# Mean squares of q and k from rounded and remaining parts instead of whole float32 products, in a one-core decoder layer

## The chip, the cores and the metric

The kernel runs on one core of a Trainium2 chip. The metric is the device time of one execution in microseconds (us). All matrices are float32. Their products are made on TensorE (PE). VectorE (DVE) and ScalarE (ACT) do the elementwise work, SyncE (SP) issues nearly all transfers.

## The reference

One decoder layer for 512 tokens of width 1024: an input projection, attention in 8 pairs of heads (4 "moba" pairs, 4 "differential" pairs), an output projection and a SwiGLU feed-forward network. The part that the change touches is the RMS norm of every head's q and k ahead of the attention:

```python
def rms_norm(x, gain):
    xf = x.astype(jnp.float32)
    xf = xf * lax.rsqrt(jnp.mean(xf * xf, axis=-1, keepdims=True) + RMS_EPS)
    return (xf * gain.astype(jnp.float32)).astype(x.dtype)
...
        mq = rms_norm(mq.reshape(B, S, MOBA_HEADS, HEAD_DIM), moba_q_norm[l]).transpose(0, 2, 1, 3)
        mk = rms_norm(mk.reshape(B, S, MOBA_HEADS, HEAD_DIM), moba_k_norm[l]).transpose(0, 2, 1, 3)
...
        dq = rms_norm(dq.reshape(B, S, DIFF_HEADS, 2, HEAD_DIM), diff_q_norm[l]).transpose(0, 2, 3, 1, 4)
        dk = rms_norm(dk.reshape(B, S, DIFF_HEADS, 2, HEAD_DIM), diff_k_norm[l]).transpose(0, 2, 3, 1, 4)
```

The mean runs over the 64 entries of a head (HEAD_DIM), for 512 tokens, two heads in a pair, q and k.

## The kernel before

**Products in parts.** Large float32 products are made of `fp32r` operands. ACT copies an operand to the rounded type (the high part), DVE subtracts that from the operand (the low part), and PE makes three products: high by high, high by low, low by high (`product`, L1484 to L1486). `fill(n)` on PE makes n such triples of the projection of the next pair, 24 for each pair (3 tiles of weights for q, k and v, 8 triples each). They are put by hand between the steps of the attention of the present pair, so that PE has work while DVE and ACT are busy.

**The order.** Every engine has its own list of steps, written out by hand: pair 0, then a loop over pairs 1 to 3, then pair 4, a loop over pairs 5 and 6, then pair 7. Engines wait for each other by counting semaphores alone.

**One pair.** For the pair t in work and the pair t+1 in preparation, the steps that matter here are:

- ACT `q_evac`/`k_evac` (function `evacuate`): the projected q or k lies in PSUM with the 64 dimensions of two heads on partitions and 512 tokens along the row. ACT writes its square (`q_squared`, `k_squared`, L591) and its product with the gain (`q_gained`, `k_gained`, L594). SP then rotates the halves by DMA.
- PE `mean_squares(t+1)` (L1516): for each of 4 blocks of 128 tokens the block of squares is the stationary operand (128x128), and two columns `IND` holding 1/64 for the first or the second head are the moving one. All is whole float32, 4 products for q and 4 for k, results in 16 columns of PSUM bank 7.
- DVE `q_rope`, `scales` (a reciprocal square root in 9 steps on those 16 columns, L925 to L943, then a copy `k_rstd_spread`, L979), `k_rope`; PE `spread_k` turns that copy (L1524); DVE `k_norm` writes `k_ready` (L1016). `scores` (L1548) and `turn_v` (L1533) of the next pair wait for `k_ready`.
- PE `turn_p(t, n)` (L1561) transposes the n-th block row of probabilities into bank 4 or 5, after DVE's `norm` (L1041 to L1050); ACT `pt_copy(t, n)` (L630) copies it out to `probsT`. In a moba pair each of the two maps a = 0, 1 has a bank of its own, 4 + a, for every n: `turn_p(t, 3)` writes the banks that `pt_copy(t, 2)` reads, and so waits for it:

```python
                    if from_(t, 1) or qt >= 1:
                        pe.wait_ge(pt_ev, n - 2)
                    bank = 4 + (a if moba else qt % 2)
```

  In a differential pair there is one map, and the two banks alternate.
- ACT `exps` (L620) waits for the maximum from DVE `maxima` (L1025 to L1031). `scores(t, n)` waits for the exponentials of the n-1-th row. DVE `mix_lo` (L1070) of the pair before waits for ACT `mix_hi` (L650). DVE `project_lo` (L950) makes the low part of a tile of weights.

Of the kernel before, what the change touches and what calls it, by code (L numbers as in the profile page):

```python
# [131 lines left out]
def build(nc, x, wt, vec, gain2, lams, ident_in, mask_in, cos_in, sin_in, out):  # L132
    with ExitStack() as ctx:
# [63 lines left out]
        SQK, _ = place("k_squared", [P, SEQ], F32, r2 + 18 * KB)  # L197
        KBC, _ = place("k_rstd_spread", [P, TT, 2, HEAD], F32, r2 + 20 * KB)
# [90 lines left out]
        v_ev = sem("v_evacuated")  # L289
        q_rot = sem("q_rotated_in")  # L290
# [252 lines left out]
        def _(act):  # L543
# [40 lines left out]
            def evacuate(p, j, bank, SQ, G, ev, col, evs, o_used):  # L584

                act.wait_ge(w_used, p * 3 + (j + 1))
                if from_(p, 1):
                    act.wait_ge(ms_s, p)
                if o_used:
                    act.wait_ge(o_sq, p - (MOBA_PAIRS + 1))  # L590
                nc.scalar.activation(SQ[:], ps[:, bank], ACT.Square).then_inc(ev, 1)  # L591
                if from_(p, 1):
                    act.wait_ge(evs, p * 3)
                nc.scalar.activation(G[:], ps[:, bank], ACT.Copy, scale=VEC[:, bass.ds(p + col, 1)]).then_inc(ev, 1)  # L594

            def q_evac(p, o_used):
                evacuate(p, 0, 0, SQQ, QG, q_ev, Q_GAIN, q_step, o_used)

            def k_evac(p, o_used):
                evacuate(p, 1, 1, SQK, KG, k_ev, K_GAIN, k_step, o_used)  # L600
# [63 lines left out]
            act.wait_ge(small_in, 16)  # L664
            for k in range(KT):
                act.wait_ge(x_turned, k + 1)
                nc.scalar.activation(H1[:, k, 0], ps[:, k], ACT.Copy, scale=VEC[:, k:k + 1]).then_inc(hh, 1)
# [243 lines left out]
        def _(dve):  # L911
# [58 lines left out]

            def scales(p):
# [136 lines left out]
            project_lo(0, 3)  # L1108
            dve.wait_ge(rope_in, 32)
            q_rope(0)  # L1110
            scales(0)
# [15 lines left out]
            project_lo(1, 3)  # L1127
            norm(0, 3, True)
            q_rope(1)
# [6 lines left out]
            with dve.Fori(1, MOBA_PAIRS) as t:  # L1136
# [9 lines left out]
                project_lo(t + 1, 3)  # L1146
                norm(t, 3, True)
                q_rope(t + 1)
# [15 lines left out]
            norm(4, 3, False)  # L1164
            project_lo(5, 3)
            q_rope(5)
# [5 lines left out]
            with dve.Fori(MOBA_PAIRS + 1, PAIRS - 1) as t:  # L1172
# [11 lines left out]
                mix_lo(t - 1, False)  # L1184
                project_lo(t + 1, 3)
                q_rope(t + 1)
# [294 lines left out]
        def _(pe):  # L1481
# [26 lines left out]
            def mean_squares(p):  # L1508

                pe.wait_ge(k_ev, p * 2 + 1)  # L1510
                if from_(p, 1):
                    pe.wait_ge(vf_s, p)
                for j, SQ in enumerate((SQQ, SQK)):
                    for tt in range(TT):
                        c = 2 * (TT * j + tt)
                        ins = nc.tensor.matmul(ps[:, 7, c:c + 2], SQ[:, tt * P:(tt + 1) * P], IND, start=True, stop=True,  # L1516
                                               skip_group_check=True)
                ins.then_inc(ms_s, 1)
# [113 lines left out]
            for n in range(12, 18):  # L1632
                project(0, n)
            mean_squares(0)
            for n in range(18, 24):
                project(0, n)
# [47 lines left out]
            turn_p(0, 3, True)  # L1684
            mean_squares(1)
            fill(2)
# [4 lines left out]
            with pe.Fori(1, MOBA_PAIRS) as t:  # L1691
# [40 lines left out]
            fill(1)  # L1732
            mean_squares(5)
            turn_p(4, 3, False)
            fill(5)
# [4 lines left out]
            with pe.Fori(MOBA_PAIRS + 1, PAIRS - 1) as t:  # L1740
# [18 lines left out]
                fill(1)  # L1759
                mean_squares(t + 1)  # L1760
                turn_p(t, 3, False)
                fill(5)
# [231 lines left out]
```

## Time and profile before

| | before |
|---|---|
| median of 3 runs | 617.97 us (617.85 to 619.09) |
| the profiled execution | 617.75 us, of which its span from first to last instruction is 615.9 us |
| granted TensorE clock | 1.000 of full speed |
| PE busy | 599.6 us, 97% of the span |
| DVE busy | 476.8 us, 77% |
| ACT busy | 312.5 us, 51% |

The attention of the eight pairs lies between about 31 and 250 us of the span. The profile gives for every instruction its start and length; an instruction of PE starts before the one ahead of it has left the array, so that what one costs is the distance between two starts, not its length. "Idle before" is the time in which the engine had nothing in work, with the instruction that ended it.

### The profile page before, as it was taken

What the parts mean: (1) busy time and instruction counts of PE and PEld (TensorE: products, weight loads), DVE (VectorE), ACT (ScalarE), POOL (GpSimd) and SP (SyncE); (2) the same over time, 40 slices, a digit from 0 to 9 for tenths busy, and PEclk for the clock granted to TensorE, in tenths of its full rate; (3) what the DMA queues carried; (4) which work ended last, traced back from release to release, by engine and by line L of the source; (5) the groups of instructions that cost most, each with busy time, mean ns of one, the idle gap of its engine ahead of it and who ended that gap; (6) DMA issues with size and microseconds to landing.
All of it is one profiled execution on the core that took longest, in us unless ns stands there. A gap on an engine that the chain in (4) does not pass through costs nothing.

```text
span 615.9 us, 10356 instructions
## 1 busy us (share of the span) xinstructions
PE 599.6 (97%) x3774; PEld 514.5 (84%) x3774; DVE 476.8 (77%) x785; ACT 312.5 (51%) x535; POOL 28.1 (5%) x28
## 2 busy tenths in 40 slices
PE   6999999999999999999999999999999999999997
PEld 5866677676768676879999999999999998888886
DVE  4867767687777878687877887788777877999774
ACT  6354546373554454544744554445544555555551
POOL 0000000000000000000000000000000012145200
PEclk9999999999999999999999999999999999999999
DMA  8413031221404041504403332234223459699901
GB/s 324 114 46 115 10 128 48 88 72 65 131 7 138 6 167 66 191 17 140 151 21 134 138 101 95 81 137 137 69 74 133 138 133 263 190 192 206 196 36 68
DMA packets 32954, 70.31 MB, mean 114 GB/s; under 512 B 3345, under 2 KB 3729, under 8 KB 32913
## 3 DMA queue, kind: packets, MB, share of 16 engines
q1 hardware_dynamic: 26608, 58.14, 28.1%
q0 software_dynamic: 6016, 11.54, 10.6%
q8 instruction: 27, 0.44, 0.3%
q10 hardware_dynamic: 288, 0.08, 0.1%
q14 instruction: 15, 0.11, 0.1%
HBM read 63.45 MB, written 2.10 MB: 106 GB/s over the span
## 4 chain that ended last, share of the span: by engine, by line
PE 89%; DVE 6%; ACT 2%; issue 2%; DMA 1%; DVEq 0%; ACTq 0%
PE ps L1484 26%; PE ps L1486 25%; PE ps L1485 25%; PE ps L1548 3%; PE ps L1561 2%; PE ps L1516 2%; PE ps L1578 1%; DVE w_lo L968 1%; ACT probs L620 1%; DVE w_lo L950 1%; PE ps L1586 1%; DMA ident<-ident 1%; PE ps L1807 1%; PE ps L1625 1%; DVE residual L1216 0%
## 5 line engine op out<-in xcount | busy, mean ns | idle before, releaser
L1484 PE MATMUL ps<-h_sum_parts,w_hi 128*128 128x256 f32 x432 | 121.1, 280 | 0.7 <-ACT q_kept L810 0.7
L1486 PE MATMUL ps<-h_sum_parts,w_lo 128*128 128x256 f32 x432 | 120.5, 279 | 0.0
L1485 PE MATMUL ps<-h_sum_parts,w_hi 128*128 128x256 f32 x432 | 120.5, 279 | 0.0
L1484 PE MATMUL ps<-h_parts,w_hi 128*128 128x512 f32 x192 | 81.3, 423 | 1.4 <-DVE h_parts L1082 1.0
L1484 PEld LDWEIGHTS ps<-h_sum_parts,w_hi 128*128 128x128 f32 x432 | 81.1, 188 | 0.9 <-ACT q_kept L810 0.9
L1486 PEld LDWEIGHTS ps<-h_sum_parts,w_lo 128*128 128x128 f32 x432 | 81.2, 188 | 0.0
L1485 PEld LDWEIGHTS ps<-h_sum_parts,w_hi 128*128 128x128 f32 x432 | 80.8, 187 | 0.0
L1486 PE MATMUL ps<-h_parts,w_lo 128*128 128x512 f32 x192 | 75.4, 393 | 0.0
L1485 PE MATMUL ps<-h_parts,w_hi 128*128 128x512 f32 x192 | 75.0, 391 | 0.0
L620 ACT ACTIVATE probs<-ps,small 128x128 f32<-128x128 f32 (+3 forms) x64 | 39.0, 614 | 51.2 <-DVE small L1031 51.2
L1484 PE MATMUL ps<-w_hi,hidden_parts 128*128 128x512 f32 x154 | 59.9, 389 | 0.0
L1486 PE MATMUL ps<-w_hi,hidden_parts 128*128 128x512 f32 x154 | 59.9, 389 | 0.0
L1485 PE MATMUL ps<-w_lo,hidden_parts 128*128 128x512 f32 x154 | 59.9, 389 | 0.0
L1484 PE MATMUL ps<-h_first_parts,w_hi 128*128 128x256 f32 x192 | 53.9, 281 | 0.0
L1486 PE MATMUL ps<-h_first_parts,w_lo 128*128 128x256 f32 x192 | 53.6, 279 | 0.0
L1485 PE MATMUL ps<-h_first_parts,w_hi 128*128 128x256 f32 x192 | 53.6, 279 | 0.0
L1484 PEld LDWEIGHTS ps<-h_parts,w_hi 128*128 128x128 f32 x192 | 36.2, 189 | 18.5 <-issue 12.4
L968 DVE TENSOR_TENSOR w_lo<-w_raw,w_hi 128x1024 fp32r<-128x1024 f32 x29 | 35.3, 1222 | 16.4 <-ACT w_hi L582 16.4
L1486 PEld LDWEIGHTS ps<-h_parts,w_lo 128*128 128x128 f32 x192 | 36.0, 188 | 8.2
L968 DVE TENSOR_TENSOR w_lo<-w_raw_odd,w_hi 128x1024 fp32r<-128x1024 f32 x25 | 30.5, 1222 | 13.2 <-ACT w_hi L582 13.2
L1485 PEld LDWEIGHTS ps<-h_parts,w_hi 128*128 128x128 f32 x192 | 36.3, 189 | 5.3
L527 POOL DMA_DIRECT2D w_raw_odd<-wt x12 | 14.6, 1214 | 537.8 <-DVE w_lo L1324 537.8
(179 smaller groups left out, 1241.1 us busy)
## 6 DMA issues: line engine op xcount, KB each, us to landing
w_raw<-wt SPq DMA_DIRECT2D x61, 512.0 KB, 4.3
w_raw_odd<-wt SPq DMA_DIRECT2D x24, 512.0 KB, 4.3
w_raw_odd<-wt POOLq DMA_DIRECT2D x12, 512.0 KB, 7.6
down_raw<-wt SPq DMA_DIRECT2D x6, 512.0 KB, 10.1
w_raw<-wt POOLq DMA_DIRECT2D x5, 512.0 KB, 10.2
residual<-x SPq DMA_DIRECT2D x4, 512.0 KB, 5.5
q_rotated<-q_gained SPq DMA_DIRECT2D x32, 64.0 KB, 2.0
k_rotated<-k_gained SPq DMA_DIRECT2D x32, 64.0 KB, 2.0
```

What stands on the lines that cost most here:

```text
L527: pool.dma_start(down_raw("B11", c).rearrange("p (f n) -> p f n", n=SEQ), down_rows(role, c), accum_op=ALU.add).then_inc(tb_added[c], 16)
L620: nc.scalar.activation(PR[qt % 2][:, a, 0:W], ps[:, 2 + a, 0:W], ACT.Exp, bias=NB[:, i:i + 1], scale=RQ[:, i:i + 1], accum_out=SUM[:, i:i ...
L950: nc.vector.tensor_tensor(WL[:, slot], RAW[:, slot], WH[:, slot].bitcast(F32), ALU.subtract).then_inc(w_lo, 1)
L968: nc.vector.tensor_tensor(WL[:, n % SLOTS], product_source(n), WH[:, n % SLOTS].bitcast(F32), ALU.subtract).then_inc(c_lo, 1)
L1484: nc.tensor.matmul(dst, lh, rh, start=start, stop=False, skip_group_check=True)
L1485: nc.tensor.matmul(dst, lh, rl, start=False, stop=False, skip_group_check=True)
L1486: return nc.tensor.matmul(dst, ll, rh, start=False, stop=stop, skip_group_check=True)
L1516: ins = nc.tensor.matmul(ps[:, 7, c:c + 2], SQ[:, tt * P:(tt + 1) * P], IND, start=True, stop=True, skip_group_check=True)
L1548: ins = nc.tensor.matmul(ps[:, 2 + a, 0:W], QF[rows[a], qs], KF[rows[a], 0:W], start=True, stop=True, skip_group_check=True)
L1561: ins = nc.tensor.transpose(ps[:, bank, kt * P:(kt + 1) * P], PR[qt % 2][:, a, kt * P:(kt + 1) * P], ident[:])
L1578: ins = nc.tensor.matmul(ps[rows, 6, qs], VF[:, kt, rows], PT[:, a, kt, qs], start=kt == 0, stop=kt == TT - 1, skip_group_check=True)
L1586: ins = nc.tensor.matmul(ps[:, 6, qs], PT[:, 0, kt, qs], VF[:, kt], start=kt == 0, stop=kt == qt, skip_group_check=True)
```

## The change

The squares are split in the same way as other operands. ACT copies them to a rounded part, DVE subtracts it from the squares, and PE multiplies both parts with the two mean columns, which have been copied once to `fp32r` (1/64 is exact there). Each whole float32 product becomes two `fp32r` products into the same two columns of PSUM. PE's `mean_squares` waits for the low parts in place of the squares, and stands later in PE's order.

```diff
@@ ScalarE, evacuate @@
                 nc.scalar.activation(G[:], ps[:, bank], ACT.Copy, scale=VEC[:, bass.ds(p + col, 1)]).then_inc(ev, 1)
+                act.wait_ge(ev, p * 2 + 1)
+                nc.scalar.activation(SQ_R[:, 0], SQ[:], ACT.Copy).then_inc(hi, 1)
...
             act.wait_ge(small_in, 16)
+            nc.scalar.activation(INDR[:], IND, ACT.Copy).then_inc(ind_s, 1)
@@ VectorE @@
+            def squares_lo(p, SQ, SQ_R, hi, lo):
+
+                dve.wait_ge(hi, p + 1)
+                nc.vector.tensor_tensor(SQ_R[:, 1], SQ[:], SQ_R[:, 0].bitcast(F32), ALU.subtract).then_inc(lo, 1)
@@ pair 0, preparing itself @@
             project_lo(0, 3)
+            q_squares_lo(0)
             dve.wait_ge(rope_in, 32)
             q_rope(0)
+            k_squares_lo(0)
             scales(0)
@@ pair 0, and the loop over pairs 1 to 3 @@
                 project_lo(t + 1, 3)
+                q_squares_lo(t + 1)
                 norm(t, 3, True)
+                k_squares_lo(t + 1)
                 q_rope(t + 1)
@@ pair 4, and the loop over pairs 5 and 6 (there behind mix_lo(t - 1)) @@
+                q_squares_lo(t + 1)
                 project_lo(t + 1, 3)
+                k_squares_lo(t + 1)
                 q_rope(t + 1)
@@ TensorE, mean_squares @@
-                pe.wait_ge(k_ev, p * 2 + 1)
+                pe.wait_ge(ind_s, 1)
                 if from_(p, 1):
                     pe.wait_ge(vf_s, p)
-                for j, SQ in enumerate((SQQ, SQK)):
+                for j, (SQ_R, lo) in enumerate(((SQQ_R, sqq_lo), (SQK_R, sqk_lo))):
+                    pe.wait_ge(lo, p + 1)
                     for tt in range(TT):
                         c = 2 * (TT * j + tt)
-                        ins = nc.tensor.matmul(ps[:, 7, c:c + 2], SQ[:, tt * P:(tt + 1) * P], IND, start=True, stop=True,
+                        qs = slice(tt * P, (tt + 1) * P)
+                        nc.tensor.matmul(ps[:, 7, c:c + 2], SQ_R[:, 0, qs], INDR[:], start=True, stop=False,
+                                         skip_group_check=True)
+                        ins = nc.tensor.matmul(ps[:, 7, c:c + 2], SQ_R[:, 1, qs], INDR[:], start=False, stop=True,
                                                skip_group_check=True)
                 ins.then_inc(ms_s, 1)
@@ TensorE's order, pair 0 preparing itself @@
-            for n in range(12, 18):
+            for n in range(12, 20):
                 project(0, n)
             mean_squares(0)
-            for n in range(18, 24):
+            for n in range(20, 24):
@@ pair 0 @@
             turn_p(0, 3, True)
+            fill(1)
             mean_squares(1)
-            fill(2)
+            fill(1)
             heads_out(0, 0, True)
@@ loop over pairs 1 to 3 @@
                 turn_p(t, 2, True)
+                turn_p(t, 3, True)
+                fill(2)
                 mean_squares(t + 1)
-                turn_p(t, 3, True)
-                fill(5)
+                fill(3)
                 heads_out(t, 0, True)
@@ pair 4, and the loop over pairs 5 and 6 @@
                 turn_p(t, 2, False)
                 fill(1)
+                turn_p(t, 3, False)
+                fill(2)
                 mean_squares(t + 1)
-                turn_p(t, 3, False)
-                fill(5)
+                fill(3)
                 heads_out(t, 0, False)
```

**PE in the loop over pairs 1 to 3.** These are PE's rows around `mean_squares`, before the change (L1561 is `turn_p`, `probs_105` the third block row of probabilities, `probs_106` the fourth; L1516 is `mean_squares`):

```order
L1561 MATMUL ps<-ident,probs_105 128x128 x6
L1510 REGISTER_ALU
L1516 MATMUL ps<-small,q_squared 128x2 x4
L1516 MATMUL ps<-small,k_squared 128x2 x4
L1556 REGISTER_ALU
L1561 MATMUL ps<-ident,probs_106 128x128 x4
L1556 REGISTER_ALU
L1561 MATMUL ps<-ident,probs_106 128x128 x4
```

And of the change, from the fourth block row on (L1595 is `turn_p` there, L1514 to L1516 a triple of `fill`, L1548 and L1550 the two products of `mean_squares`, of which 16 rows alternate so):

```order
L1595 MATMUL ps<-ident,probs_109 128x128 x4
L1590 REGISTER_ALU
L1595 MATMUL ps<-ident,probs_109 128x128 x4
L1514 MATMUL ps<-h_parts,w_hi 128x512
L1515 MATMUL ps<-h_parts,w_hi 128x512
L1516 MATMUL ps<-h_parts,w_lo 128x512
L1514 MATMUL ps<-h_parts,w_hi 128x512
L1515 MATMUL ps<-h_parts,w_hi 128x512
L1516 MATMUL ps<-h_parts,w_lo 128x512
L1544 REGISTER_ALU
L1548 MATMUL ps<-head_means,q_squared_parts 128x2
L1550 MATMUL ps<-head_means,q_squared_parts 128x2
```

The mean squares stood between the transposes of the third and the fourth block row. Now these two follow each other at once, and the mean squares stand two triples behind them.

**ACT in the same loop.** Before, from the last exponentials to the copies out (L620 `exps`, L591 and L594 `k_evac`, L630 `pt_copy` of the third block row):

```order
L620 ACTIVATE probs_106,small<-ps,small 128x512 x2
L586 REGISTER_ALU
L591 ACTIVATE k_squared<-ps 128x512
L594 ISA
L594 ACTIVATE k_gained<-ps,small 128x512
L626 REGISTER_ALU
L630 ACTIVATE probsT<-ps 128x3x128
```

And of the change (L628 `exps`, L638 `pt_copy`):

```order
L628 ACTIVATE probs_109,small<-ps,small 128x512 x2
L592 REGISTER_ALU
L597 ACTIVATE k_squared<-ps 128x512
L600 ISA
L600 ACTIVATE k_gained<-ps,small 128x512
L602 ACTIVATE k_squared_parts<-k_squared 128x512
L634 REGISTER_ALU
L638 ACTIVATE probsT<-ps 128x3x128
```

The rounded copy of k's squares stands ahead of the first copy of the third block row.

**DVE in the loop over pairs 5 and 6.** Before, from `mix_lo` (L1070) by `project_lo` (L950) to the end of `q_rope` (L992):

```order
L1070 SCALAR_TENSOR_TENSOR mixed_parts<-ps,small,mixed_parts 128x512
L949 REGISTER_ALU
L950 TENSOR_TENSOR w_lo<-w_raw,w_hi 128x1024
L996 REGISTER_ALU
L987 ISA
L988 TENSOR_TENSOR q_roped<-q_gained,cos 128x512
L989 ISA
L990 TENSOR_TENSOR q_rotated<-q_rotated,sin 128x512
L991 REGISTER_ALU
L992 TENSOR_TENSOR q_ready<-q_roped,q_rotated 128x512
```

And of the change (L1090 `mix_lo`, L983 the low parts of the squares, L959 `project_lo`):

```order
L1090 SCALAR_TENSOR_TENSOR mixed_parts<-ps,small,mixed_parts 128x512
L982 REGISTER_ALU
L983 TENSOR_TENSOR q_squared_parts<-q_squared,q_squared_parts 128x512
L958 REGISTER_ALU
L959 TENSOR_TENSOR w_lo<-w_raw,w_hi 128x1024
L983 TENSOR_TENSOR k_squared_parts<-k_squared,k_squared_parts 128x512
L1016 REGISTER_ALU
L1007 ISA
L1008 TENSOR_TENSOR q_roped<-q_gained,cos 128x512
```

Two subtractions stand between `mix_lo` and `q_rope`, one on each side of `project_lo`.

## Rows read from the trace of the kernel before

**Rows 1.** Busy time by stretch, pair 2: us; then PE, PEld, DVE, ACT.

```profile
89.40:117.30 27.90, 27.90 (x150) 19.91 (x148) 20.29 (x47) 14.47 (x34) 0.00 (x0) 1.00 0.26 75
```

**Rows 2.** Timeline, first mean squares: start, length, engine, line, operation, tiles.

```profile
24.73 0.95 PE L1516 MATMUL ps<-small,q_squared 128*128 128x2 f32 x8
...
25.53 1.03 PE L1516 MATMUL ps<-small,k_squared 128*128 128x2 f32 x8
...
26.43 0.49 PE L1484 MATMUL ps<-h_parts,w_hi 128*128 128x512 f32 x1
```

**Rows 3.** Groups of weight loads by form: busy us, mean ns, idle before.

```profile
L1485 PEld LDWEIGHTS ps<-h_parts,w_hi 128*128 128x128 f32 x192 | 36.3, 189 | 5.3
...
L1516 PEld LDWEIGHTS ps<-small,k_squared 128*128 128x128 f32 x64 | 7.8, 192 | 0.0
```

**Rows 4.** Timeline, pair 1 with the preparation of pair 2.

```profile
78.03 0.69 ACT L594 ACTIVATE k_gained<-ps,small 128x512 f32<-128x512 f32 x1
78.22 0.82 PE L1561 MATMUL ps<-ident,probs 128*128 128x128 f32 x6
...
78.75 0.87 ACT L630 ACTIVATE probsT<-ps 128x384 f32<-128x384 f32 x2
78.88 0.95 PE L1516 MATMUL ps<-small,q_squared 128*128 128x2 f32 x8
...
80.58 1.07 PE L1561 MATMUL ps<-ident,probs 128*128 128x128 f32 x8
...
82.19 0.39 PE L1484 MATMUL ps<-h_parts,w_hi 128*128 128x512 f32 x1
...
82.88 0.39 PE L1484 MATMUL ps<-h_parts,w_hi 128*128 128x512 f32 x1
```

**Rows 5.** Timeline, pair 0 with the preparation of pair 1.

```profile
48.63 0.68 ACT L594 ACTIVATE k_gained<-ps,small 128x512 f32<-128x512 f32 x1
...
49.20 0.78 ACT L620 ACTIVATE probs<-ps,small 128x512 f32<-128x512 f32 x1
...
55.49 0.17 DVE L925 SCALAR_TENSOR_TENSOR small<-ps,small 128x16 f32<-128x16 f32 x1 [1.61 <-PE ps L1516]
...
61.77 0.49 PE L1548 MATMUL ps<-k_ready,q_ready 64*128 64x128 f32 x4 [0.89 <-DVE k_ready L1016]
```

**Rows 6.** Timeline, pair 5 with the preparation of pair 6.

```profile
191.44 0.75 DVE L1070 SCALAR_TENSOR_TENSOR mixed_parts<-ps,small,mixed_parts 128x512 f32 x1 [1.59 <-ACT mixed_parts L650]
192.11 1.22 DVE L950 TENSOR_TENSOR w_lo<-w_raw,w_hi 128x1024 fp32r<-128x1024 f32 x1
...
193.24 0.69 DVE L988 TENSOR_TENSOR q_roped<-q_gained,cos 128x512 f32<-128x512 f32 x1
...
193.85 0.68 DVE L990 TENSOR_TENSOR q_rotated<-q_rotated,sin 128x512 f32<-128x512 f32 x1
...
195.17 0.17 DVE L925 SCALAR_TENSOR_TENSOR small<-ps,small 128x16 f32<-128x16 f32 x1
...
199.57 0.69 DVE L1016 TENSOR_TENSOR k_ready<-k_roped,ps 128x512 f32<-128x512 f32 x1
...
200.50 0.49 PE L1548 MATMUL ps<-k_ready,q_ready 64*128 64x128 f32 x4 [0.72 <-DVE k_ready L1016]
```

**Rows 7.** Timeline, the first PE step of pair 7.

```profile
228.90 0.63 PE L1533 MATMUL ps<-ident,v_by_dim 128*128 128x128 f32 x4 [1.32 <-DVE k_ready L1016]
```

**Rows 8.** Timeline, from pair 4 to pair 5.

```profile
170.75 0.69 DVE L1016 TENSOR_TENSOR k_ready<-k_roped,ps 128x512 f32<-128x512 f32 x1 [0.56 <-PE ps L1524]
...
172.78 0.43 DVE L1025 TENSOR_TENSOR ps<-ps,mask 128x256 f32<-128x256 f32 x1 [0.20 <-PE ps L1548]
...
175.13 0.70 PE L1548 MATMUL ps<-k_ready,q_ready 64*128 64x256 f32 x4 [0.37 <-ACT probs L620]
```

**Rows 9.** Timeline, the first scores of pair 0.

```profile
31.29 0.69 DVE L1016 TENSOR_TENSOR k_ready<-k_roped,ps 128x512 f32<-128x512 f32 x1 [0.37 <-PE ps L1524]
...
34.51 0.49 PE L1548 MATMUL ps<-k_ready,q_ready 64*128 64x128 f32 x4
```

More of the change, by code:

```diff
@@ L197, in build @@
         SQK, _ = place("k_squared", [P, SEQ], F32, r2 + 18 * KB)
+        INDR, _ = place("head_means", [P, 2], F32R, r2 + 2 * KB)
+        SQQ_R, _ = place("q_squared_parts", [P, 2, SEQ], F32R, r2 + 4 * KB)
+        SQK_R, _ = place("k_squared_parts", [P, 2, SEQ], F32R, r2 + 12 * KB)
         KBC, _ = place("k_rstd_spread", [P, TT, 2, HEAD], F32, r2 + 20 * KB)
@@ L289, in build @@
         v_ev = sem("v_evacuated")
+        ind_s = sem("head_means_ready")
+        sqq_hi, sqq_lo = sem("q_squared_hi_ready"), sem("q_squared_lo_ready")
+        sqk_hi, sqk_lo = sem("k_squared_hi_ready"), sem("k_squared_lo_ready")
         q_rot = sem("q_rotated_in")
@@ L582, in product_hi, with evacuate @@
                 nc.scalar.activation(WH[:, n % SLOTS], product_source(n), ACT.Copy).then_inc(c_hi, 1)
-            def evacuate(p, j, bank, SQ, G, ev, col, evs, o_used):
+            def evacuate(p, j, bank, SQ, SQ_R, hi, G, ev, col, evs, o_used):
                 act.wait_ge(w_used, p * 3 + (j + 1))
@@ L594, in evacuate @@
                 nc.scalar.activation(G[:], ps[:, bank], ACT.Copy, scale=VEC[:, bass.ds(p + col, 1)]).then_inc(ev, 1)
+                act.wait_ge(ev, p * 2 + 1)
+                nc.scalar.activation(SQ_R[:, 0], SQ[:], ACT.Copy).then_inc(hi, 1)
             def q_evac(p, o_used):
-                evacuate(p, 0, 0, SQQ, QG, q_ev, Q_GAIN, q_step, o_used)
+                evacuate(p, 0, 0, SQQ, SQQ_R, sqq_hi, QG, q_ev, Q_GAIN, q_step, o_used)
             def k_evac(p, o_used):
-                evacuate(p, 1, 1, SQK, KG, k_ev, K_GAIN, k_step, o_used)
+                evacuate(p, 1, 1, SQK, SQK_R, sqk_hi, KG, k_ev, K_GAIN, k_step, o_used)
             def v_evac(p):
@@ L969, in product_lo, with q_squares_lo, k_squares_lo @@
                                         ALU.subtract).then_inc(c_lo, 1)
+            def squares_lo(p, SQ, SQ_R, hi, lo):
+                dve.wait_ge(hi, p + 1)
+                nc.vector.tensor_tensor(SQ_R[:, 1], SQ[:], SQ_R[:, 0].bitcast(F32), ALU.subtract).then_inc(lo, 1)
+            def q_squares_lo(p):
+                squares_lo(p, SQQ, SQQ_R, sqq_hi, sqq_lo)
+            def k_squares_lo(p):
+                squares_lo(p, SQK, SQK_R, sqk_hi, sqk_lo)
             def scales(p):
@@ L1127, in _ @@
             project_lo(1, 3)
+            q_squares_lo(1)
             norm(0, 3, True)
+            k_squares_lo(1)
             q_rope(1)
@@ L1164, in _ @@
             norm(4, 3, False)
+            q_squares_lo(5)
             project_lo(5, 3)
+            k_squares_lo(5)
             q_rope(5)
@@ L1732, in _ @@
             fill(1)
+            turn_p(4, 3, False)
+            fill(2)
             mean_squares(5)
-            turn_p(4, 3, False)
-            fill(5)
+            fill(3)
             heads_out(4, 0, False)
@@ L1759, in _ @@
                 fill(1)
+                turn_p(t, 3, False)
+                fill(2)
                 mean_squares(t + 1)
-                turn_p(t, 3, False)
-                fill(5)
+                fill(3)
                 heads_out(t, 0, False)
```

## The prediction

> **What bounds the kernel now.** I read the busy times by stretch first. In the loop over pairs 1 to 3 PE is busy without a gap (27.90 of 27.90 us in one pair, DVE 20.29, ACT 14.47) [rows 1]. There only PE's own work and new waits of PE count. Then I read, in the timeline, where PE stands idle. At the joints between pairs 0 and 1, 5 and 6, 6 and 7 it waits for `k_ready` (0.89, 0.72 and 1.32 us) [rows 5, 6, 7], the end of a chain on DVE: `q_rope`, `scales`, `k_rope`, `k_norm`. At these joints anything put into DVE's chain is paid in full. Last I read what stands close to a wait already: the copies out of the transposes on ACT in the moba pairs [rows 4].
>
> **PE's own work.** The eight float32 products of a pair show as 16 pieces. The second eight take 26.43 - 25.53 = 0.90 us, 0.112 us each. The first eight take 0.80 us, since the weights of the first piece were loaded while the product ahead of it ran; a piece whose load is hidden costs about 0.02 us [rows 2]. So a piece is paid for its load of 128x128 weights, not for its two columns. After the change there are 8 x 2 = 16 `fp32r` products, each with a load of its own: 16 pieces again, since no other `fp32r` product is split in two. What one with two columns costs no row shows. Its bounds are 0.02 us (load hidden) and 0.22 us (two pieces each, as float32 is made). The load of an `fp32r` operand is recorded at 189 ns, that of the float32 squares at 192 ns [rows 3], nearly the same, so I take 0.112 us. PE's own work then stays: 16 x 0.112 against 16 x 0.112. A small extra is that the last two-column product no longer stands ahead of a transpose but ahead of a triple, whose load it can't hide. I put 0.04 us on each of pairs 2 to 5, 0.15 us in all.
>
> The Trainium skill speaks against equal loads (TensorE: Matmul & The Clock Gate, "Weight-path perf modes"): Fast Weight Load is on for 128 weights whose type is not FP32, measured at about twice the speed. If `fp32r` counts as not FP32, the sum below would be by that page about 1.8 instead of 6.0 us. The loads in this trace, 189 against 192 ns, don't bear it out.
>
> **Pair 0.** PE's mean squares move two triples back, 2 x 0.69 us (a triple is 82.88 - 82.19) [rows 4], and DVE's two subtractions stand in a stretch in which DVE then waits for PE anyway. `scales` and all behind it come at most 1.5 us later, so `k_ready` at the latest at 31.29 + 0.69 + 1.5 = 33.5; `scores` wants it at 34.51 [rows 9]. The cover is 1.0 us; nothing is paid. Without it the excess would be paid one for one. ACT's copies there lie in its idle time.
>
> **Preparation of pair 1.** Here the chain is on the path. Mean squares end one triple later, so `scales` (55.49, released by them) [rows 5] starts about 0.69 to 0.77 us later, and behind it DVE runs straight to `k_ready` and PE's `scores` at 61.77, where PE idles already. The q copy is hidden. The k copy delays `exps` at 49.20, which followed `k_gained` at once [rows 5], by 0.5 us, and the last `norm` with it, but DVE idled 1.61 us ahead of `scales` [rows 5], which with the later start makes 2.3 us, and the delay and the two subtractions (0.61 each, below) need 1.7. Cost: **0.75 us** (0.5 to 1.2).
>
> **Pairs 1 to 3.** Two things meet at `turn_p(t, 3)`. Before, mean squares (78.88 to 80.58, 1.70 us) lay between the transposes of the third and the fourth block row [rows 4], and covered ACT's copies of the third, which free the banks. Now PE wants the banks at 78.88. ACT starts `k_gained` at 78.03, and the next operation follows 0.57 us later (48.63 to 49.20) [rows 5]: at 78.60 comes the new rounded copy, of 512 columns, for which I take 0.50 us. The copy out starts at 79.10 instead of 78.75; two take 0.87 us, the first ends after about 0.48. The semaphore frees PE near 79.66: a new idle of **0.78 us** in each of three pairs, 2.35 us. The bounds are 0.4 (no delay by the rounded copy) and 1.0. PE is full there, so it is paid. Behind it nothing more is late: DVE takes k's low part when ACT has it (79.2), `q_rope` ends near 81.9, mean squares near 83.8, `k_rope` near 88.2, about when `spread_k` is done with PE 0.8 us later than before. That last margin is only some 0.1 us.
>
> **From pair 4 to pair 5.** `norm` precedes the subtractions, so `turn_p(4, 3)` is ready. DVE gets two operations of 0.61 us (193.24 to 193.85 is one of 128x512) [rows 6] ahead of `q_rope`. `k_norm` (170.75) had waited 0.56 us for PE [rows 8]; it starts 1.22 - 0.56 - 0.1 = 0.6 us later, `k_ready` comes at 172.0 for `scores` at 172.2, and `project_lo` behind it holds `maxima` (172.78, idle 0.20 before) by **0.29 us**. That chain ends in the wait at 175.13 [rows 8], so it is paid (0 to 0.6).
>
> **Pairs 5 and 6.** DVE starts `mix_lo` when ACT releases it (191.44) and from there works without a gap to `k_norm` (199.57) and PE's `scores` (200.50, idle 0.72 before) [rows 6]. Two subtractions put into this chain make it 2 x 0.61 = **1.22 us** longer (up to 1.4, at the recorded 0.69 each). PE now wants the mean squares at 192.4, and q's low part is there at 192.9, k's (192.11 + 0.61 + 1.13 + 0.69) at 194.6: PE idles 0.4 and 0.9 us there. That is not paid twice: it uses up the idle time ahead of `scores`, and the mean squares end at 195.5, before `scales` can start (195.17 + 1.22). The same for pair 6, whose chain ends at 228.90 with 1.32 us of idle [rows 7]. Together 2.44 us.
>
> **The sum.** 0.15 + 0.75 + 2.35 + 0.29 + 2.44 = 5.98 us. Nothing downstream gives it back: after pair 7 PE is full again. The profiled execution took 617.75 us, of which the span is 615.9; it would take 623.7. The median of the runs shown is 617.97, so I forecast 624.0 us, 1.0% slower.
>
> **Rivals.**
>
> *Cheaper loads.* If an `fp32r` piece with two columns cost half, 0.056 us, PE would save 15 x 0.056 = 0.84 us (the first piece is cheap already) in each of five places: pair 0's own preparation, that of pair 1 (where the chain starts at the end of the mean squares) and the three full pairs, 4.2 us. The joints to pairs 5, 6 and 7 would keep their 2.7 us, being DVE's. 617.97 + 6.0 - 4.2 = 619.8 us. For it: the type is another. Against it: 189 against 192 ns. The Trainium skill's Fast Weight Load, named above, would give this.
>
> *Not slower.* The same mechanism at its floor: each load hidden as the first one in a group is, 0.02 us a piece. A group saves 15 x 0.092 = 1.38 us in the same five places, 6.9 us against 6.0: 617.1 us. It decides at 6.0 / 75 = 0.080 us saved on a piece, that is at a piece of 0.032 us. Against it: seven pieces in a row never did that in float32.
>
> *Two pieces each.* If a two-column `fp32r` product is made as float32 is, every group is 1.8 us longer, paid in six pairs, with little in the last two: 617.97 + 6.0 + 11 = 635 us. Nothing in the trace hints at it.
>
> *The waits are hidden.* If ACT's copy is short and semaphores come early, the four mechanisms shrink to less than 1 us: 618.5 us. Against it: DVE's chain in pairs 5 and 6 has no gap.
>
> **How the numbers follow.** Forecast 0.81, cheaper loads 0.08, floor 0.03, two pieces 0.03, hidden 0.05. The forecast's own bounds: 0.5 + 1.2 + 0 + 2.44 = 4.1 us gives 622.1, and 1.2 + 3.0 + 0.6 + 2.8 + 0.4 = 8.0 us gives 626.0. The range reaches a little toward the cheaper loads and as much toward margins of 0.1 us that may break: 620.5 to 627. About 0.2%, 1.2 us, is what a measurement of this kernel can tell from no change. Faster 0.04, within 0.2% 0.07, slower 0.89.
>
> **What would show it.** Right: 16 pieces of about 0.11 us at the new mean squares; PE idle 0.8 us at `turn_p(t, 3)` of pairs 1 to 3, released by ACT's copy to `probsT`; PE waiting for DVE's low parts in pairs 5 and 6; `scores(6, 0)` and `turn_v(7)` each 1.2 us later than the steps ahead of them explain. Wrong: pieces of another length, above all; no idle at the fourth transposes; or a joint of pairs 1 to 4 at which PE waits for `k_ready`, the margin of 0.1 us gone.

## The result and the profile after

The changed kernel takes 626.71 us, median of four executions (626.45 to 629.43); the kernel before, on the same chip, 617.91 (617.62 to 619.09). The ratio is 1.0149, 95% interval 1.0118 to 1.0180: 1.5% slower. The forecast was 624.0 us in a range of 620.5 to 627.0. The sign was right. The median lies 0.3 us inside the upper end, and the ratio applied to the 617.97 us that the forecast started from gives 627.2, just outside it. The size was too small by 2.7 us.

The page of the profiled execution, its span, busy time and granted clock:

```profile
span 624.6 us, 10389 instructions
PE 604.6 (97%) x3774; PEld 517.1 (83%) x3774; DVE 486.4 (78%) x801; ACT 320.4 (51%) x552; POOL 28.1 (4%) x28
PEclk9999999999998999999999999999999999999999
```

The span is 8.7 us longer than before. PEclk shows the clock granted to TensorE in each of 40 equal slices of the span, in tenths of full speed. The thirteenth slice stands a digit lower than the rest; before, none did. The mean granted clock is 0.995, and was 1.00 before.

PE's waits after: tiles and line that wait, engine and line that release them; us in all, times, longest.

```profile
PE ps L1595 <- ACT probsT L638: 2.2, 3, 0.8
...
PE ps L1582 <- DVE k_ready L1036: 1.6, 1, 1.6
PE ps L1548 <- DVE k_squared_parts L983: 1.4, 2, 0.7
PE ps L1567 <- DVE k_ready L1036: 1.1, 1, 1.1
...
PE ps L1548 <- DVE q_squared_parts L983: 0.5, 2, 0.3
```

The first is the predicted wait at `turn_p(t, 3)`, three times. The second is the joint to pair 1, 1.6 us where [rows 5] had 0.89. The third and fifth are the predicted waits for the low parts in pairs 5 and 6, and the fourth is the joint to pair 7, 1.1 us where [rows 7] had 1.32.

The new mean squares of pair 1, PE's timeline. In the full listing 16 products stand in a row, of L1548 and L1550 in turn; here are the first, the second and the last, and the triple behind:

```profile
54.13 0.17 PE L1548 MATMUL ps<-head_means,q_squared_parts 128*128 128x2 f32 x1
54.16 0.25 PE L1550 MATMUL ps<-head_means,q_squared_parts 128*128 128x2 f32 x1
...
55.73 0.25 PE L1550 MATMUL ps<-head_means,k_squared_parts 128*128 128x2 f32 x1
55.84 0.49 PE L1514 MATMUL ps<-h_parts,w_hi 128*128 128x512 f32 x1
```

From the second to the last are 14 steps in 1.57 us, 0.112 us each: the length of a piece of the float32 products in [rows 2]. The first follows in 0.03 us. The loads of q's parts, by form (busy us, mean ns):

```profile
L1550 PEld LDWEIGHTS ps<-head_means,q_squared_parts 128*128 128x128 f32 x32 | 6.1, 191 | 0.3
```

191 ns, as the 192 of [rows 3]. The forecast's rivals on the price of a product fall here: a piece is not cheaper than before, and a two-column product is one piece.

The timeline at the fourth transposes of pair 1, which answers to [rows 4]:

```profile
78.57 0.69 ACT L600 ACTIVATE k_gained<-ps,small 128x512 f32<-128x512 f32 x1
...
78.78 0.82 PE L1595 MATMUL ps<-ident,probs 128*128 128x128 f32 x6
79.14 0.64 ACT L602 ACTIVATE k_squared_parts<-k_squared 128x512 fp32r<-128x512 f32 x1
...
79.66 0.88 ACT L638 ACTIVATE probsT<-ps 128x384 f32<-128x384 f32 x2
79.81 0.69 DVE L983 TENSOR_TENSOR k_squared_parts<-k_squared,k_squared_parts 128x512 fp32r<-128x512 f32 x1 [0.50 <-ACT k_squared_parts L602]
...
80.30 1.06 PE L1595 MATMUL ps<-ident,probs 128*128 128x128 f32 x8 [0.70 <-ACT probsT L638]
```

ACT's rounded copy takes 0.52 us of the queue (79.14 to 79.66; 0.50 was taken) and comes 0.57 us behind `k_gained`, as taken. PE waits for the copy out. The bracket says 0.70 us of idle. The eight transposes begin 1.52 us after the six, which take 6 x 0.109 = 0.65 us of starts, so the stall in starts is 0.87 us against the 0.78 forecast; the idle in brackets is smaller by the end that the profile puts behind the last matmul.

The part that the forecast lacked, PE's timeline in pair 5:

```profile
195.96 0.39 PE L1515 MATMUL ps<-h_parts,w_hi 128*128 128x512 f32 x1
196.18 0.40 PE L1516 MATMUL ps<-h_parts,w_lo 128*128 128x512 f32 x1
196.84 0.27 PE L1548 MATMUL ps<-head_means,q_squared_parts 128*128 128x2 f32 x1 [0.26 <-DVE q_squared_parts L983]
...
198.58 0.27 PE L1548 MATMUL ps<-head_means,k_squared_parts 128*128 128x2 f32 x1 [0.68 <-DVE k_squared_parts L983]
...
200.47 0.63 PE L1515 MATMUL ps<-h_parts,w_hi 128*128 128x512 f32 x1
200.90 0.63 PE L1516 MATMUL ps<-h_parts,w_lo 128*128 128x512 f32 x1
```

The same pair of products starts 0.22 us apart at 195.96 and 0.43 us apart at 200.47. Busy time by stretch says why (length; then PE, PEld, DVE, ACT, POOL; granted clock; DMA share; GB/s):

```profile
195.00:199.00 4.00, 3.05 (x20) 2.37 (x18) 3.56 (x5) 1.72 (x3) 0.00 (x0) 1.00 0.60 171
199.00:206.00 7.00, 7.00 (x26) 6.13 (x26) 5.30 (x17) 1.54 (x2) 0.00 (x0) 0.51 0.27 86
206.00:210.00 4.00, 4.00 (x31) 3.29 (x30) 2.82 (x5) 0.00 (x0) 0.00 (x0) 1.00 0.00 0
```

For some 6.8 us, from 199.07 on, while the products on k's squares run, the granted clock is at its lower level (1.2 GHz), although PE is busy all the time. Ahead of it PE had waited 0.26 and 0.68 us for the low parts and worked on products of two columns in between.

How much later the products for the second block row of scores of each pair start than before is the ledger of the whole. The gain is the delay that one pair adds to the delay of the pair ahead of it:

```
pair                        0      1      2      3      4      5      6      7
after - before, us      -0.13   0.54   1.56   2.56   3.61   4.05   7.53   8.70
gain of delay, us       -0.13   0.67   1.02   1.00   1.05   0.44   3.48   1.17
forecast, us             0      0.75   0.82   0.82   0.82   0.33   1.22   1.22
```

### The profile page after: what moved, and what is told of

Its sections match the earlier page's. It is cut to its first block, busy times and chain, and to the rows that moved or that the text cites. A ratio compares the mean times of both kernels' runs of the same rounds, so it can differ in the third digit from the quotient of the medians.

```text
span 624.6 us, 10389 instructions
## 1 busy us (share of the span) xinstructions
PE 604.6 (97%) x3774; PEld 517.1 (83%) x3774; DVE 486.4 (78%) x801; ACT 320.4 (51%) x552; POOL 28.1 (4%) x28
## 4 chain that ended last, share of the span: by engine, by line
PE 83%; DVE 9%; ACT 3%; issue 3%; DMA 1%; DVEq 0%; ACTq 0%
PE ps L1514 25%; PE ps L1516 24%; PE ps L1515 24%; PE ps L1582 3%; PE ps L1595 2%; DVE small L1048 2%; ACT probs L628 1%; PE ps L1612 1%; PE ps L1620 1%; PE ps L1550 1%; DVE w_lo L959 1%; DVE ps L1045 1%; PE ps L1548 1%; DVE w_lo L977 1%; DMA ident<-ident 1%
## 5 line engine op out<-in xcount | busy, mean ns | idle before, releaser
L1514 PE MATMUL ps<-h_sum_parts,w_hi 128*128 128x256 f32 x432 | 121.1, 280 | 0.7 <-ACT q_kept L819 0.7
L1516 PE MATMUL ps<-h_sum_parts,w_lo 128*128 128x256 f32 x432 | 120.5, 279 | 0.0
L1514 PE MATMUL ps<-h_parts,w_hi 128*128 128x512 f32 x192 | 82.8, 431 | 1.3 <-DVE h_parts L1102 1.0
L1514 PEld LDWEIGHTS ps<-h_sum_parts,w_hi 128*128 128x128 f32 x432 | 81.1, 188 | 0.9 <-ACT q_kept L819 0.9
L1516 PEld LDWEIGHTS ps<-h_sum_parts,w_lo 128*128 128x128 f32 x432 | 81.2, 188 | 0.0
L1516 PE MATMUL ps<-h_parts,w_lo 128*128 128x512 f32 x192 | 76.2, 397 | 0.0
L1515 PE MATMUL ps<-h_parts,w_hi 128*128 128x512 f32 x192 | 75.8, 395 | 0.0
L628 ACT ACTIVATE probs<-ps,small 128x128 f32<-128x128 f32 (+3 forms) x64 | 39.0, 614 | 48.6 <-DVE small L1051 48.6
L1514 PE MATMUL ps<-w_hi,hidden_parts 128*128 128x512 f32 x154 | 59.9, 389 | 0.0
L1516 PE MATMUL ps<-w_hi,hidden_parts 128*128 128x512 f32 x154 | 59.9, 389 | 0.0
L1514 PE MATMUL ps<-h_first_parts,w_hi 128*128 128x256 f32 x192 | 53.9, 281 | 0.0
L1516 PE MATMUL ps<-h_first_parts,w_lo 128*128 128x256 f32 x192 | 53.6, 279 | 0.0
L1514 PEld LDWEIGHTS ps<-h_parts,w_hi 128*128 128x128 f32 x192 | 36.7, 191 | 18.3 <-issue 12.3
L1516 PEld LDWEIGHTS ps<-h_parts,w_lo 128*128 128x128 f32 x192 | 36.5, 190 | 8.5
```

The source lines that it names most:

```text
L628: nc.scalar.activation(PR[qt % 2][:, a, 0:W], ps[:, 2 + a, 0:W], ACT.Exp, bias=NB[:, i:i + 1], scale=RQ[:, i:i + 1], accum_out=SUM[:, i:i ...
L1514: nc.tensor.matmul(dst, lh, rh, start=start, stop=False, skip_group_check=True)
L1515: nc.tensor.matmul(dst, lh, rl, start=False, stop=False, skip_group_check=True)
L1516: return nc.tensor.matmul(dst, ll, rh, start=False, stop=stop, skip_group_check=True)
```

## The experiments

Ratios are to the kernel before on the same chip. "After" is the changed kernel; "ledger" is the delay of the second scores against the kernel before, as above. It is read by its gains from pair to pair, since the scores of pair 0 come anywhere between 0.13 us earlier and 1.44 us later in profiled executions, in kernels too that don't differ there from the kernel before.

The kernel before took 618.57 us beside experiments 1 to 3, 618.3 beside experiments 4 and 6 (all but the last kernel of 4), 618.08 beside the rest, and 617.91 beside the first measurement. Times of different experiments so compare to some 0.7 us only; ratios are safer.

**1. The order alone, then the products alone.** The kernel before with the new order on PE and nothing else (in the loop over pairs 1 to 3; the other places accordingly):

```diff
                 turn_p(t, 2, True)
-                mean_squares(t + 1)
                 turn_p(t, 3, True)
-                fill(5)
+                fill(2)
+                mean_squares(t + 1)
+                fill(3)
```

> The kernel before with PE's new order alone: whole float32 products, no copies, no subtractions. My theory (the new order uncovers ACT's copies out of the transposes in pairs 1 to 3 and starts the chain to k_ready of pair 1 one triple later, and the rest of the loss belongs to the split): PE idles 0.4 to 0.5 us at the fourth transposes of each of three pairs, and the scores of pair 1 come 0.7 us later: 2.1 us over the kernel before, about 620.0 us, the granted clock never below full in the attention. Rival (the order is where most of the loss is made, the split is hidden): over 623 us.

Measured: 621.54 us, ratio 1.0056 (1.0038 to 1.0075). Its PE waits:

```profile
PE ps L1548 <- DVE k_ready L1016: 2.3, 2, 1.6
...
PE ps L1561 <- ACT probsT L630: 1.0, 3, 0.3
```

The ledger: 0.71 us at the joint to pair 1, 0.65 in each of pairs 1 to 3, 0.2 to pair 5, nothing at the last two joints. So the joint to pair 1 is paid by the order alone. Of the 1.0 us in each full pair 0.65 is the order's (0.51 of it a stall in starts at the fourth transposes) and 0.37 the rounded copy's. Two of the four executions, the profiled one among them, were at full clock (620.56 and 620.61), two were not (622.46 and 622.83, mean clock 0.997), against the expectation that the clock stays full. So the order alone can let the clock fall too; no profile shows where.

The other half is the changed kernel with the old order on PE, its diff the reverse of the one above:

> The changed kernel with PE's old order: the split stays, the mean squares stand where they stood. My theory: in pairs 5 and 6 PE reaches the mean squares before DVE has the low parts and idles 2.3 and 0.9 us there, of which 0.7 and 1.3 us were idle before, in pair 4 1.3 us, in pairs 1 to 3 0.2 us each; without a fall of the clock 617.9 + 1.3 + 0.6 + 2.4 + 1.9 = 624 us, and with such waits the clock falls at least once, as in the changed kernel: 626 to 629 us. Rival (the new order is itself the loss): close to 621 us.

Measured: 634.01 us, ratio 1.0242 (1.0220 to 1.0265), 5 us above the upper end of what was expected.

```profile
PE ps L1548 <- DVE q_squared_parts L983: 4.4, 3, 2.1
PE ps L1548 <- DVE k_squared_parts L983: 3.3, 7, 0.8
```

Where the new order is missing, PE waits 7.7 us for the parts, and the clock falls four times in the profiled execution (mean 0.984 to 0.989 over the four). So the new order, which costs 0.6% on the float32 kernel, is worth some 6 to 7 us to the changed one (0.9% by the ratios, 7.3 us by the medians): it gives the parts time to be made. Order and products can't be added up.

**2. The type of the products.** After, with the mean squares as whole float32 products again, but the parts still made and PE still waiting for them:

```diff
-                for j, (SQ_R, lo) in enumerate(((SQQ_R, sqq_lo), (SQK_R, sqk_lo))):
+                for j, (SQ, lo) in enumerate(((SQQ, sqq_lo), (SQK, sqk_lo))):
                     pe.wait_ge(lo, p + 1)
...
-                        nc.tensor.matmul(ps[:, 7, c:c + 2], SQ_R[:, 0, qs], INDR[:], start=True, stop=False,
-                                         skip_group_check=True)
-                        ins = nc.tensor.matmul(ps[:, 7, c:c + 2], SQ_R[:, 1, qs], INDR[:], start=False, stop=True,
+                        ins = nc.tensor.matmul(ps[:, 7, c:c + 2], SQ[:, tt * P:(tt + 1) * P], IND, start=True, stop=True,
                                                skip_group_check=True)
```

> The changed kernel with one edit: the copies, subtractions, waits and the order stay, but PE makes the eight whole float32 products of the squares, so the parts are made and not used. My theory: 16 pieces of 0.11 us either way, the same waits, the same fall of the clock after the waits at the mean squares of pair 5: within 0.5 us of the changed kernel, 626.7 us. Rival (two-column fp32r products are what lets the clock fall): no fall, about 624.4 us.

Measured: 628.09 us, ratio 1.0163 (1.0140 to 1.0186). Two of its four executions are at the time of after (626.80 and 626.87, mean clock 0.994 and 0.995), two are 2.5 us above (0.992 and 0.989). The median is 1.4 us above the changed kernel's, not within the 0.5 expected, but the two ratio intervals overlap, and it isn't faster: none of the loss is shown to hang on the type. The low clock stays too, but elsewhere: in the profiled execution at 64.2 and at 231.4 us, some 3.4 us each. At the joint to pair 6 PE waits 0.27 and 0.68 us for the parts, as in the changed kernel, and this time the clock stays full behind it and the joint adds 1.16 us.

**3. No wait for the parts.** After, with the mean squares of pairs 5 and 6 behind all five triples:

```diff
                 turn_p(t, 3, False)
-                fill(2)
+                fill(5)
                 mean_squares(t + 1)
-                fill(3)
```

> The changed kernel with the mean squares of the loop over pairs 5 and 6 behind all five triples instead of behind two. My theory (the clock falls because idle time of PE and products that only load weights come together): PE no longer waits at the mean squares, idles about 1 us ahead of spread_k instead, the chain on DVE stays as long; the clock doesn't fall, 2.3 us less than the changed kernel, 624.4 us. Rival (the total idle time of PE decides, wherever it stands): the clock falls all the same, 626.7 us or more.

Measured: 626.27 us, ratio 1.0119 (1.0102 to 1.0136). Where the clock had been low, it is full:

```profile
196.00:206.00 10.00, 9.02 (x59) 7.87 (x58) 8.10 (x21) 5.29 (x8) 0.00 (x0) 1.00 0.58 181
```

The joints to pairs 6 and 7 now add 1.16 and 1.19 us, as the 1.22 forecast, and PE waits for `k_rstd_spread` and `k_ready` instead:

```profile
205.65 0.66 PE L1558 MATMUL ps<-ident,k_rstd_spread 128*128 128x128 f32 x4 [0.98 <-DVE k_rstd_spread L999]
...
208.62 0.49 PE L1582 MATMUL ps<-k_ready,q_ready 64*128 64x128 f32 x4 [0.72 <-DVE k_ready L1036]
```

With the waits for the parts gone, the chain on DVE is paid just the same, and the clock fall there is gone with its 3.48 - 1.16 = 2.3 us. The median hardly moved: the profiled execution, the slowest of the four, has a fall at 65 us, at the joint to pair 1, which the edit doesn't touch, and two others have its mean clock of 0.997. The one at full clock took 624.94. The 624.4 expected took no such fall into account, and the median is nearer to the rival's 626.7. What speaks against the rival is the place of the fall: PE still idles 1.7 us ahead of pair 6, and none follows there.

**4. Each stall by itself.** After with two triples between the third and the fourth transposes in pairs 1 to 3:

```diff
                 turn_p(t, 2, True)
-                turn_p(t, 3, True)
                 fill(2)
+                turn_p(t, 3, True)
                 mean_squares(t + 1)
```

> The changed kernel with the two triples ahead of the fourth transposes in the loop over pairs 1 to 3 (third transposes, two triples, fourth transposes, mean squares, three triples). My theory: the idle time of 0.87 us at the fourth transposes goes, three times, and with it 2.6 us or a little more: 624.0 us; pairs 5 and 6 with their fall of the clock stay. Rival (the copies wait reappears elsewhere, for instance as a wait for k_ready at the next pair): no more than 1 us less, 625.7 us or more.

Measured: 624.35 us, ratio 1.0101 (1.0086 to 1.0115). The wait for `probsT` is not in its list of PE's waits, and a full pair adds 0.07 us instead of 1.02, 2.9 us less in three. The median is only 2.2 to 2.4 us less, since the clock is low for longer: the mean clock is 0.992 in three of the four executions, and the profile has falls of 6.8 and 3.4 us at the joints to pairs 6 and 7.

After, with DVE's three subtractions (the two new ones and `project_lo`) ahead of `mix_lo` in pairs 5 and 6:

```diff
-                mix_lo(t - 1, False)
                 q_squares_lo(t + 1)
                 project_lo(t + 1, 3)
                 k_squares_lo(t + 1)
+                mix_lo(t - 1, False)
```

> The changed kernel with DVE's three subtractions in the loop over pairs 5 and 6 ahead of mix_lo, in the 1.6 us in which DVE waited for ACT. My theory: PE no longer waits at the mean squares, the clock stays full, and the chain to k_ready is shorter even than before the change, by about 0.4 us a pair: 626.7 - 2.3 - 2 x 1.2 - 2 x 0.4 = 621.2 us. Rival (the fall of the clock has nothing to do with these waits): the clock falls still, 623.5 us.

Measured: 622.29 us, ratio 1.0066 (1.0052 to 1.0081). DVE had stood 1.59 us ahead of `mix_lo` [rows 6]; the subtractions fill that. The joints to pairs 6 and 7 now give 0.47 and 0.50 us instead of taking 3.48 and 1.17, and no clock fall is left in pairs 5 to 7. Three of the four executions are at full clock (622.07 to 622.40); the profiled one, 623.35, has a fall at 64.5 us, at the joint to pair 1.

Both together:

> The changed kernel with both repairs. The places are far apart, so my theory has them add: 626.7 - 2.7 - 5.5 = 618.5 us, within 0.2% of the kernel before. Rival (they share a cost, for instance because time won in pairs 1 to 3 is lost at the joint to pair 5): 620 us or more.

Measured: 619.77 us, ratio 1.0018 (1.0006 to 1.0030), ten executions at two levels: four of 617.97 to 618.13 at a mean clock of 1.0 or 0.999, six of 619.75 to 620.83 at 0.996 or 0.997. The expected time is nearly the first level. What makes the second stands in the profile:

```profile
60.00:64.00 4.00, 2.42 (x18) 1.39 (x17) 3.79 (x6) 0.60 (x1) 0.00 (x0) 1.00 0.00 0
64.00:68.50 4.50, 4.50 (x17) 3.23 (x17) 1.67 (x6) 0.99 (x4) 0.00 (x0) 0.62 0.00 0
```

PE is idle 1.58 us for `k_ready` of pair 1, and behind it the clock is low for most of the next stretch. That wait is the triple ahead of the mean squares of pair 1. That triple is taken away in the next kernel, which is this one with

```diff
             turn_p(0, 3, True)
-            fill(1)
             mean_squares(1)
-            fill(1)
+            fill(2)
```

> The changed kernel with both repairs of before and the mean squares of pair 1 again directly behind the fourth transposes of pair 0 (two triples behind them). In the run with both repairs some executions took 618.0 us at full clock and others 619.8 to 620.8 us with a fall of the clock behind the wait for k_ready of pair 1, which had grown to 1.6 us. My theory (a longer wait of PE at this joint lets the clock fall in some executions): the wait is back near 0.9 us, no execution falls, and all take 617.3 us or so. Rival (the falls at this joint have another cause): executions still lie at two levels, 617.3 and 619.8 us.

Measured: 617.87 us over eleven executions (617.03 to 618.40), ratio 0.9993 (0.9984 to 1.0002): the time of the kernel before. The same two stretches:

```profile
60.00:64.00 4.00, 3.10 (x20) 2.08 (x17) 3.65 (x7) 0.60 (x1) 0.00 (x0) 1.00 0.00 0
64.00:68.50 4.50, 4.50 (x25) 3.24 (x24) 2.62 (x8) 2.22 (x9) 0.00 (x0) 1.00 0.00 0
```

The wait is 0.90 us, as in [rows 5], and the clock is full, here and in all eleven executions. The expected time was 617.3. With 0.7 us less idle time at one joint the slower level was gone.

**5. Idle time alone.** The kernel before, with float32 products and in its own order, and one more wait of PE in pairs 5 and 6 (for DVE's `mix_lo`, on which nothing depends there):

```diff
                 fill(1)
+                pe.wait_ge(ml_s, t)
                 mean_squares(t + 1)
```

> The kernel before with one wait added: in the loop over pairs 5 and 6 PE's mean squares wait for mix_lo of the pair before, a wait that PE makes later in any case. No product, copy or subtraction is added. PE idles some 1.6 us ahead of the mean squares of pairs 6 and 7, about as much as in the changed kernel; the idle time ahead of k_ready shrinks in return. Without an effect on the clock: 0.9 us at pair 6 and 0.3 us at pair 7, 619.3 us. My theory (idle time ahead of products that only load weights lets the clock fall, whatever type the products have and whatever DVE does): the clock falls in most executions and 2 to 4 us come on top, 621.5 to 623 us. Rival (the fall needs something else of the change): 619.3 us at full clock.

Measured: 624.09 us over six executions (620.60 to 624.73), ratio 1.0077 (1.0052 to 1.0103): four at a mean clock of 0.992, two (620.60 and 620.72) at 0.997. PE's timeline at the first of the two waits, and the stretches around it:

```profile
192.66 1.58 PE L1516 MATMUL ps<-small,q_squared 128*128 128x2 f32 x8 [1.69 <-DVE mixed_parts L1070]
```

```profile
186.00:192.00 6.00, 4.98 (x26) 3.81 (x24) 3.54 (x10) 3.77 (x8) 0.00 (x0) 1.00 0.53 154
193.00:200.00 7.00, 7.00 (x28) 6.28 (x28) 6.12 (x18) 1.55 (x2) 0.00 (x0) 0.52 0.46 162
```

The eight q pieces take 194.10 - 192.66 = 1.44 us instead of 0.80 to 0.90: the clock is low already. Float32 products behind 1.7 us of idle time let it fall just so. The clock fell, as the theory had it, and the time is even 1 us above the theory's range: the ledger adds 4.03 us at pair 6 for a wait of 1.69.

**6. The other way round.** The kernel before with what the runs had shown of its joints: DVE's `project_lo` ahead of `mix_lo` in pairs 5 and 6, and the mean squares of pair 1 ahead of the fourth transposes of pair 0.

```diff
-                mix_lo(t - 1, False)
                 project_lo(t + 1, 3)
+                mix_lo(t - 1, False)
...
-            turn_p(0, 3, True)
             mean_squares(1)
+            turn_p(0, 3, True)
```

> The kernel before, without the change, with two moves: DVE's project_lo ahead of mix_lo in the loop over pairs 5 and 6, and PE's mean squares of pair 1 ahead of the fourth transposes of pair 0. My theory (the joints are bound by DVE's chain to k_ready): PE's idle time ahead of the scores of pair 6 (0.72 us) and of pair 7 (1.32 us, of it at most 1.13) goes and 0.7 of the 0.97 us at pair 1: 2.4 us less than before, 615.5 us. Rival (those waits only move to the next one): within 0.5 us of before.

Measured: 615.55 us, ratio 0.9951 (0.9938 to 0.9964), five executions of 614.57 to 615.68; a sixth took 1195.77 us and isn't in the ratio. It beats both kernels. PE's waits for `k_ready`, which came to 2.9 us before (0.89 + 0.72 + 1.32, [rows 5, 6, 7]):

```profile
PE ps L1533 <- DVE k_ready L1016: 0.2, 1, 0.2
```

The joints to pairs 6 and 7 give 1.17 and 1.20 us here, with `project_lo` alone ahead of `mix_lo`; with the two new subtractions there as well (experiment 4) they give 0.47 and 0.50. So even in the better place the new subtractions cost 0.7 us a joint: the three take 0.61 + 1.13 + 0.61 = 2.35 us of DVE, 0.76 us more than the 1.59 us for which it stood idle.

**7. After once more.** The changed kernel as it is, for the scatter of its clock:

> The changed kernel once more, beside the two others on the same chip, for how often and where the clock falls. Theory: in every execution it falls at least once (granted clock 0.995 or lower), 626.5 us with one fall and about 629 us with more. Rival (the falls of the first four executions were chance): some executions stay at full clock and take about 624.5 us.

Measured: 626.54 us (625.50 to 626.88), ratio 1.0137 (1.0122 to 1.0152), mean clock 0.994 or 0.995 in all four. The low stretches of its profile begin at 199.4 and at 230.2 us and last some 3.4 us each; those of the first profile were one, of 6.8 us. The joints to pairs 6 and 7 add 1.95 and 1.57 us. That falls come is stable here, where and how long is not.

The profiled executions together say more than any one of them. Where PE waits for something ahead of or among the mean squares of pairs 5 and 6, at least one fall follows there: in all four with the changed kernel's waits (after twice, experiment 2, the first kernel of experiment 4; the joint to pair 6 in three, that to pair 7 in three) and in both with longer waits (the second kernel of experiment 1, experiment 5). In the seven without such waits there is none. At the joint to pair 1, eight have a wait of 1.57 or 1.58 us for `k_ready`, and four of these have a fall behind it.

## Why the prediction was right in sign and short in size

**PE's own work: right.** A two-column product is a piece of 0.112 us, as was taken, 16 to a pair. The Trainium skill (TensorE: Matmul & The Clock Gate, "LDWEIGHTS (loading the stationary operand)") gives nearly the same price: a load of P columns takes P / 1.2 ns, 107 ns for 128; the trace has steps of 112 ns from load to load. The Trainium skill's Fast Weight Load (same page, "Weight-path perf modes"), which by the forecast's estimate would have made the sum about 1.8 us, isn't seen: the loads of q's parts are recorded at 191 ns, those of the float32 squares at 192 [rows 3]. "Cheaper loads", "not slower" and "two pieces each" are refuted by the rows on the pieces; experiment 2 finds no gain from the float32 type either. "The waits are hidden" is refuted by the waits in the profile after.

**Pair 0: right.** -0.13 us in one profiled execution and 0.07 in the other, inside the scatter of this stage, which is wider than 1 us: no cost is seen, and a small one couldn't be.

**Preparation of pair 1: right.** 0.67 us against 0.75; the order alone gives 0.71.

**Pairs 1 to 3: right in the mechanism, short in the size.** `turn_p(t, 3)` waits for ACT's copy to `probsT`, with the rounded copy ahead of it. Delay gained is 3.07 us in the three, against 2.35 and the 0.04 us a pair set beside it, 2.47 in all. The stall is 0.87 us where 0.78 was put, since PE came free 0.64 us behind the start of the copy out and not 0.56. A further 0.14 us a pair shows in this kernel and, beside its stall of 0.51 us, in the order alone. 0.04 of it was expected; the rest I can't put down to a row. Experiment 4 shows that all but 0.07 us of the 1.02 goes when the two groups of transposes are parted.

**Pair 4 to pair 5: right.** 0.44 us against 0.29 + 0.04.

**Pairs 5 and 6: the term of DVE's chain right, the step on PE's waits wrong.** Two subtractions of a pitch of 0.61 us are paid in full: 1.16 and 1.19 us where the clock is full (experiment 3), 1.17 at pair 7 in after, against 1.22. The step that failed is the sentence on the waits for the low parts: "That is not paid twice: it uses up the idle time ahead of `scores`". In time this holds. But the waits moved from ahead of `scores` to a place beside sixteen products of two columns, and there the granted clock fell to its lower level for 6.8 us. That cost 2.3 us and no term stood for it, and no rival either; the sum took the clock as full throughout. With the waits gone, the fall there was gone (experiments 3 and 4). With waits at the same place put alone into the kernel before, falls came (experiment 5), though these waits were longer, 1.7 us. So the cause of the falls in pairs 5 and 6 is shown to be PE's waits at that place, whichever type the products have. Not shown is that each such wait brings a fall: in experiment 2 the same waits at pair 5 brought none. What the number of narrow products adds wasn't tried.

**The sum.** Of the 8.70 us, 2.26 more than forecast come at the joint to pair 6, 0.61 in pairs 1 to 3, 0.11 at the joint to pair 5; the other three are 0.26 less. That is 5.98 + 2.72 = 8.70 us. The forecast's own bounds reached 8.0 us, so the range held the median only because it went a little beyond them: that was luck and not the mechanism.

**What stays open.** What combination of idle time and work decides whether the clock falls. The kernel before idles 1.32 us at the joint to pair 7 [rows 7] and its clock never fell in any execution of the experiments; with 1.6 us at the joint to pair 1 and both repairs it fell in six of ten executions (experiment 4), and with 0.9 us there in none of eleven. Why the same kernel falls at one place in one execution and elsewhere in the next wasn't tried.

## What to carry to other kernels

An operation moved out of TensorE's way is paid on the engine that takes it over: here 16 pieces stayed 16 pieces, while two copies and two subtractions a pair lengthened ACT's queue in the full pairs and DVE's chain at the joints. Before adding such work, find the idle time on that engine and the queue position that uses it: the same two subtractions cost 1.2 us a joint behind `mix_lo` and 0.7 us ahead of it. Compare with the kernel before as good as the same moves make it: moving `project_lo` helped there too, so that the repaired change at 617.87 us faces a kernel without it at 615.55. And where a change gathers waits on TensorE next to narrow products (here 0.9 to 1.7 us in all), put a price on a fall of its clock as a case of its own, even if the waits themselves are hidden.

## What the runs showed of the hardware

- The granted clock fell to half in a kernel in which PE is busy 97% of its span, behind idle times of 1.6 to 1.7 us (experiments 4 and 5), and behind waits of 0.26 and 0.68 us with narrow products between and after them. By the ledgers, against the same joint at full clock, a fall of 3.4 us costs 1.5 to 1.6 us at the joint to pair 1, what shows at pair 2 included (experiments 2 to 4), 0.8 at that to pair 6 and 0.4 at that to pair 7 (experiment 7); one of 6.8 us costs 2.3 at the joint to pair 6. In experiment 5, less the 1.69 - 0.72 = 0.97 and 1.65 - 1.32 = 0.33 us that the longer waits explain, 6.8 us cost some 3.1 and 3.4 us some 1.7 (estimates). That is never more than half the length of the fall, which the doubled steps would give. That it is less where idle time of PE behind the fall is used up fits the rows (PE's wait for `k_ready` of pair 6, 0.72 us before, is gone in after) and wasn't tested by itself.
- Such falls split the times of one program into levels: 618.0 and 619.8 to 620.8 us (experiment 4), 620.6 and 624.0 to 624.7 (experiment 5), 620.6 and 622.5 to 622.8 (the order alone). A median over three runs can land on either; the mean clock of each execution tells them apart.
- An `fp32r` weight load of 128 columns is neither faster nor slower than float32's, 187 to 192 ns recorded and 0.112 us apart; a two-column `fp32r` product is one piece, a float32 one two.
